# Attention input projection on raw x: the norm vector in the weights, the root behind, query latents first

## The chip, the cores and the metric

The kernel runs as one program on one core of a Trainium2 chip. A core has a matrix engine (TensorE, PE in the rows), three engines for the other work (VectorE is DVE, ScalarE is ACT, GpSimd is POOL), a queue processor (SyncE, SP), and 16 DMA engines that move data between the chip's memory (HBM) and the core's SBUF. Matmul results land in 8 PSUM banks. The engines run side by side and wait for each other through semaphores. The metric is the device time of one execution in microseconds (us); lower is better.

## What is computed

A two-layer decoder trunk over 256 tokens of width 1024, all in float32. Layer 0 is latent attention and a dense SwiGLU, layer 1 is a gated recurrence and a mixture of eight experts, then a final norm. The change is in the first step of layer 0:

```python
def rms_norm(x, g):
    y = x * lax.rsqrt(jnp.mean(x * x, axis=-1, keepdims=True) + EPS)
    return y * g

hn = rms_norm(h, mix_norm[0])                 # h is x, 256 x 1024
proj = hn @ w_in                              # 1024 x 672
c_q, c_kv, k_r = proj[:384], proj[384:640], proj[640:672]     # of the last axis
q = rms_norm(c_q, q_norm_g) @ w_q_up          # 384 x 1536, 16 heads of 64 + 32
kv = rms_norm(c_kv, kv_norm_g) @ w_kv_up      # 256 x 2048, 16 heads of 64 + 64
qr, kr = apply_rope(q[64:96], cos, sin), apply_rope(k_r, cos, sin)
# then causal attention with keys [kn, kr], where kr is the same for all heads
```

## The kernel before

**Precision.** A float32 product is made from three matmuls (`mm3`, L251 to L255) on operands that are split in a high and a low part of type float32r. So each weight chunk is loaded to `w_raw`, ScalarE writes its high part to `w_hi` (`split_hi`, L204 to L212), VectorE writes the rest to `w_lo` (`split_lo`, L214 to L220), and only then TensorE may use it. `w_raw` has 6 slots, `w_hi` and `w_lo` have 3. A slot of `w_raw` comes free at the low split (`lo_ready`), a slot of `w_hi`/`w_lo` when TensorE has used its chunk (`chunk_used`), so chunk c can be split only after chunk c-3 has been used.

**Chunks of the start.** Chunks 0 to 2 are `mla_w_in` (rows in blocks of 128: 2, 3 and 3 blocks, 672 columns each), 3 to 5 are `mla_w_q_up` (1536 columns), 6 and 7 `mla_w_kv_up` (2048), 8 to 11 `mla_w_o`. SyncE loads them all in that order through one queue (L516 to L532).

**Start of the program.** x arrives in `h`, two tiles of 128 tokens. ScalarE squares and sums each tile and takes the root (`norm_act`, L285 to L299), VectorE takes the reciprocal and multiplies x by it and by the norm vector `gain`, which is broadcast over 128 partitions (`norm_dve`, L309 to L321). TensorE transposes the result with the identity (`transpose_pe`), ScalarE and VectorE split it into `hnT_hi` and `hnT_lo`. Then TensorE makes the latents, chunk by chunk: for each chunk both token tiles and both parts, the query latents (384 columns, banks 4 and 5) and the key/value latents with the rotary key (288 columns, banks 6 and 7), L849 to L870.

**Behind the latents.** VectorE multiplies the query latents by `qg` into `cqv` (L714), TensorE transposes them (L877), they are split into `cT_hi`, `cT_lo` (L595, L720), and the product with `w_q_up` runs (L886 to L906). The row roots of both latents come from squares (L589, L603) and are applied later. VectorE computes the rotation angles (L693 to L708) and ScalarE their sine and cosine (L579 to L582). The rotary key is rotated (L743 to L762), transposed, copied to `krT` by ScalarE (L611), and GpSimd copies it to the rows of all 16 heads in `kT` (L559). The kn product (L908 to L920) needs chunk 7 split. The attention itself reads `kT` from L938 on.

**What sets the order.** The order on each engine is written by hand. Every engine does its instructions strictly in the order of its block, and each wait stands in front of one instruction and holds back all behind it. Lines of the loops behind the attention are not touched.

Of the kernel before, what the change touches and what calls it, by code (L numbers as in the profile page):

```python
# [34 lines left out]
P = 128  # L35
# [77 lines left out]
def trunk(nc, w, out):  # L113
# [5 lines left out]
    def sem(name):  # L119
        return ctx.enter_context(nc.semaphore(name))  # L120

    with ctx:
# [316 lines left out]
        with ph:  # L439
# [10 lines left out]
            halfpi = sb("halfpi", [P, 1], where=ph)  # L450
            mask = sb("mask", [P, 3 * P], where=ph)
# [42 lines left out]
            krT_ready = sem("krT_ready")  # L494
            kr_spread = sem("kr_spread")
# [21 lines left out]
            def _(sp):  # L517
# [3 lines left out]
                load_chunk(0)  # L521
                load_chunk(1)
# [4 lines left out]
                for c in range(2, RAW):  # L527
                    load_chunk(c)
# [6 lines left out]
            def _(pool):  # L535
# [16 lines left out]
                for b in (0, 2):  # L552
# [6 lines left out]
                nc.gpsimd.tensor_copy(kT[NOPE:QD, :, :],  # L559
                                      krT[NOPE:QD, :].unsqueeze(1).broadcast_to([ROPE, HEADS, SEQ])  # L560
                                      ).then_inc(kr_spread, 1)

            @block.scalar
            def _(act):
                load_gain(0, "mix_norm", 0)
                act.wait_ge(const_ready, 1)
                warm_sqrt()
                for t in range(TT):
                    norm_act(0, t, lambda t, n: act.wait_ge(x_loaded[t], 16))
                split_hi(0)  # L570
                for t in range(TT):
                    transpose_act(0, 0, t)
                for c in range(1, 3):
                    split_hi(c)
                load_gain(1, "ffn_norm", 0)
                split_hi(3)
# [8 lines left out]
                split_hi(4)  # L585
# [12 lines left out]

                cT_act(0)
                cT_act(1)  # L600
                act.wait_ge(chunk_used, C_IN + N_IN)
# [4 lines left out]
                nc.scalar.activation(rms[:], ss[:], ACT.Sqrt).then_inc(cq_rms, 1)  # L606
# [75 lines left out]
            def _(dve):  # L682
                for t in range(TT):
                    norm_dve(0, t)
                split_lo(0)
                for t in range(TT):
                    transpose_dve(0, 0, t)
                for c in range(1, 3):
                    split_lo(c)
                split_lo(3)  # L690
# [19 lines left out]
                split_lo(4)  # L710
# [6 lines left out]
                def cT_dve(b):  # L717
# [6 lines left out]

                cT_dve(0)
                cT_dve(1)

                dve.wait_ge(cq_squared, 2 * TT)
                sv = ss[:, :].rearrange("p (t a) -> p a t", a=2)
                nc.vector.tensor_scalar(sv[:, 0, :], sv[:, 0, :], 1.0 / QL, EPS, ALU.mult, ALU.add)  # L730
                nc.vector.tensor_scalar(sv[:, 1, :], sv[:, 1, :], 1.0 / KVL, EPS, ALU.mult, ALU.add
                                        ).then_inc(cq_ms, 1)
# [24 lines left out]
                for t in range(TT):  # L757
                    kr = bank[6 + t][:, KVL:KVL + ROPE].rearrange("p (a b) -> p a b", a=1)
                    last = rotate(krp[:, t:t + 1, NOPE:QD], kr, t, 1)
                    if t + 1 < TT:  # L760
                        dve_link(last)
# [82 lines left out]
            def _(pe):  # L844
                pe.wait_ge(const_ready, 2)
                transpose_pe(0, 0, 0)
                transpose_pe(0, 0, 1)

                for c, (k0, k1) in enumerate(IN_ROWS):  # L849
                    chunk_here(C_IN + c)  # L850

                    def latents(t, part):
                        n0, n1 = ((0, QL), (QL, MLA_IN))[part]
                        transposed(0, t, (k1 - 1) // 4)
                        for kt in range(k0, k1):
# [1320 lines left out]
```

## Time and profile before

| | us |
|---|---|
| time before, median of 3 runs | 1505.37 |
| lowest and highest of them | 1503.89, 1506.86 |
| the profiled execution's own time | 1503.19 |
| its span in the trace | 1501.4 |
| TensorE busy | 1456.5 (97% of the span) |
| VectorE busy | 1152.8 (77%) |
| ScalarE busy | 1001.6 (67%) |
| GpSimd busy | 32.5 (2%) |

The page also divides the span in 40 slices of 37.5 us and gives the busy share of each in tenths:

```profile
PE   6889999999999899999999999999999999999997
DVE  5575555545576588889889888888898888888997
ACT  5665444334565567787787777777777778777775
DMA  9313888555653279999999999999999999999993
```

The first slice is the start of the program up to 37.5 us. In it TensorE is busy for six tenths and the DMA engines for nine. A share over the whole span says little of such a stretch, so the stretch is read by its own rows. In the trace a row's start is counted from the start of the span, so 1.8 us of the execution's own time lie around the span.

### The profile page before, as it was taken

The numbers are of one execution on the slowest core, as the hardware profiler recorded it, in microseconds if no ns is written. First come the engines' busy times: TensorE is split into PE (matmuls) and PEld (weight loads), VectorE is DVE, ScalarE is ACT, GpSimd is POOL, SyncE is SP. The second block draws the span as 40 slices with busy tenths as digits, with TensorE's granted clock in tenths as the row PEclk, the third lists the DMA queues.
The fourth block names the chain that finished last, engine by engine and source line by source line (L and its number), as shares of the span: only waits on it lengthen the run. The fifth ranks groups of instructions, "written<-read, shape, count | busy, mean of one in ns | idle before, by whom it ended". The sixth has DMA issues, their size and how long they took to land.

```text
span 1501.4 us, 19116 instructions
## 1 busy us (share of the span) xinstructions
PE 1456.5 (97%) x6972; PEld 1208.3 (80%) x6972; DVE 1152.8 (77%) x939; ACT 1001.6 (67%) x915; POOL 32.5 (2%) x74
## 2 busy tenths in 40 slices
PE   6889999999999899999999999999999999999997
PEld 6757888888997788878888888887887887888886
DVE  5575555545576588889889888888898888888997
ACT  5665444334565567787787777777777778777775
POOL 0000000000000020000000000000000000000100
PEclk9999999999999889999999999999999999999999
DMA  9313888555653279999999999999999999999993
GB/s 342 112 57 128 255 272 270 173 192 182 199 176 105 99 296 394 377 365 385 388 360 383 374 371 376 380 380 370 393 369 366 393 377 360 401 373 364 409 395 133
DMA packets 141375, 453.95 MB, mean 302 GB/s; under 512 B 10768, under 2 KB 11152, under 8 KB 141072
## 3 DMA queue, kind: packets, MB, share of 16 engines
q1 hardware_dynamic: 137232, 446.43, 80.9%
q0 software_dynamic: 1152, 4.19, 0.7%
q10 hardware_dynamic: 2944, 2.70, 0.6%
q8 instruction: 30, 0.49, 0.1%
q14 instruction: 17, 0.14, 0.0%
HBM read 438.61 MB, written 14.68 MB: 302 GB/s over the span
## 4 chain that ended last, share of the span: by engine, by line
PE 89%; DVE 6%; ACT 2%; issue 2%; DMA 0%; DVEq 0%; ACTq 0%
PE bank L253 28%; PE bank L255 27%; PE bank L254 27%; DVE w_lo L218 3%; PE bank L2089 2%; ACT w_hi L211 1%; PE bank L2034 0%; DVE hnT_lo L345 0%; DVE cqv L792 0%; PE bank L2046 0%; PE bank L1120 0%; PE bank L1534 0%; DVE hn L319 0%; PE bank L948 0%; PE bank L1529 0%
## 5 line engine op out<-in xcount | busy, mean ns | idle before, releaser
L218 DVE TENSOR_TENSOR w_lo<-w_raw,w_hi 128x2048 fp32r<-128x2048 f32 (+1 forms) x407 | 929.5, 2288 | 242.6 <-ACT w_hi L211 242.5
L211 ACT ACTIVATE w_hi<-w_raw 128x2048 fp32r<-128x2048 f32 (+1 forms) x407 | 777.5, 1914 | 312.1 <-PE bank L255 308.1
L253 PE MATMUL bank<-w_hi,xT_hi 128*128 128x512 f32 x896 | 352.9, 394 | 5.5 <-DVE w_lo L218 5.5
L255 PE MATMUL bank<-w_hi,xT_lo 128*128 128x512 f32 x896 | 349.1, 390 | 0.0
L254 PE MATMUL bank<-w_lo,xT_hi 128*128 128x512 f32 x896 | 348.9, 389 | 0.0
L253 PEld LDWEIGHTS bank<-w_hi,xT_hi 128*128 128x128 f32 x896 | 168.2, 188 | 44.7 <-DVE w_lo L218 11.1
L255 PEld LDWEIGHTS bank<-w_hi,xT_lo 128*128 128x128 f32 x896 | 168.2, 188 | 35.6
L254 PEld LDWEIGHTS bank<-w_lo,xT_hi 128*128 128x128 f32 x896 | 168.3, 188 | 33.8
L253 PE MATMUL bank<-w_hi,hT_hi 128*128 128x512 f32 x448 | 176.5, 394 | 0.0
L255 PE MATMUL bank<-w_hi,hT_lo 128*128 128x512 f32 x448 | 174.7, 390 | 0.0
L254 PE MATMUL bank<-w_lo,hT_hi 128*128 128x512 f32 x448 | 174.4, 389 | 0.0
L253 PE MATMUL bank<-w_hi,hnT_hi 128*128 128x512 f32 (+2 forms) x384 | 150.0, 391 | 3.1 <-DVE w_lo L218 1.7
L255 PE MATMUL bank<-w_hi,hnT_lo 128*128 128x512 f32 (+2 forms) x384 | 148.0, 385 | 0.0
L254 PE MATMUL bank<-w_lo,hnT_hi 128*128 128x512 f32 (+2 forms) x384 | 148.0, 385 | 0.0
L255 PEld LDWEIGHTS bank<-w_hi,hT_lo 128*128 128x128 f32 x448 | 84.1, 188 | 17.9
L254 PEld LDWEIGHTS bank<-w_lo,hT_hi 128*128 128x128 f32 x448 | 84.2, 188 | 17.0
L253 PEld LDWEIGHTS bank<-w_hi,hT_hi 128*128 128x128 f32 x448 | 84.1, 188 | 16.8
L253 PEld LDWEIGHTS bank<-w_hi,hnT_hi 128*128 128x128 f32 x384 | 72.8, 189 | 18.6 <-DVE w_lo L218 3.7
L255 PEld LDWEIGHTS bank<-w_hi,hnT_lo 128*128 128x128 f32 x384 | 72.7, 189 | 14.0
L254 PEld LDWEIGHTS bank<-w_lo,hnT_hi 128*128 128x128 f32 x384 | 72.9, 190 | 13.2
L1817 ACT ACTIVATE hT_hi<-bank 128x512 fp32r<-128x512 f32 x56 | 33.0, 589 | 26.8 <-PE bank L2089 26.8
L253 PE MATMUL bank<-w_hi,hidT_hi 128*128 128x512 f32 x112 | 43.8, 391 | 0.0
(297 smaller groups left out, 1216.3 us busy)
## 6 DMA issues: line engine op xcount, KB each, us to landing
w_raw<-in_moe_w_gate SPq DMA_DIRECT2D x112, 1024.0 KB, 6.9
w_raw<-in_moe_w_up SPq DMA_DIRECT2D x112, 1024.0 KB, 7.0
w_raw<-in_moe_w_down SPq DMA_DIRECT2D x112, 1024.0 KB, 6.9
w_raw<-in_hgrn_w_in SPq DMA_DIRECT2D x16, 1024.0 KB, 5.5
w_raw<-in_ffn_w_gate SPq DMA_DIRECT2D x14, 1024.0 KB, 7.6
w_raw<-in_ffn_w_up SPq DMA_DIRECT2D x14, 1024.0 KB, 7.1
w_raw<-in_ffn_w_down SPq DMA_DIRECT2D x14, 1024.0 KB, 4.9
routed<-zero SPq DMA_DIRECT2D x11, 512.0 KB, 9.9
```

Source lines behind the costliest of these rows:

```text
L211: nc.scalar.activation(w_hi[:, c % SPLIT, 0:n], w_raw[:, c % RAW, 0:n], ACT.Copy).then_inc(hi_ready, 1)
L218: nc.vector.tensor_tensor(w_lo[:, c % SPLIT, 0:n], w_raw[:, c % RAW, 0:n], w_hi[:, c % SPLIT, 0:n].bitcast(F32), ALU.subtract).then_inc(lo ...
L253: nc.tensor.matmul(o, a[0], b[0], start=start, stop=False)
L254: nc.tensor.matmul(o, a[0], b[1], start=False, stop=False)
L255: return nc.tensor.matmul(o, a[1], b[0], start=False, stop=stop)
L1817: nc.scalar.activation(hT_hi[:, HT[b], :, :], bank4(T_[b % 2]), ACT.Copy).then_inc(hT_hi_ready, 1)
L2089: last = nc.tensor.transpose(bank[T_[b % 2]][:, j * P:(j + 1) * P], hid2[:, b % 2, j * P:(j + 1) * P], ident[:])
```

## The change

- The latents are made from raw x. The transposes read `h` as it lands, and `norm_dve` and its product into `hn` are gone from this place. The squares and the root of x are still computed, behind the splits of chunks 0 to 2, and their reciprocal `rx` is applied behind the projection: its square goes into the roots of the latents, and `rx` into the rotary key (`krs`).
- The norm vector is loaded as one value per weight row (`gcol`, 128 x 8, each element 4 bytes, on ScalarE's queue) and multiplied into the weights of chunks 0 to 2 in the splits themselves, one instruction for each block of 128 rows (`split_in_hi`, `split_in_lo`). The broadcast `gain` load of 512 KB is gone.
- The loads go x tile 0, chunk 0, x tile 1, chunk 1, chunk 2, and the three small loads after that.
- The latents go all query parts first, over all three chunks, then the key/value parts. `chunk_used` is counted in the second pass, and the transposes of the query latents stand inside it, after its second chunk. The splits of chunks 3 and 4 move behind the squares of the query latents and behind their transposes' copies.
- The copy of the rotary key to all heads is a DMA issued by GpSimd in place of a GpSimd instruction.

```diff
+            def split_in_hi(c):
+                nc.scalar.wait_ge(raw_loaded[c % RAW], 16)
+                k0, k1 = IN_ROWS[c]
+                for k in range(k0, k1):
+                    part = slice((k - k0) * MLA_IN, (k - k0 + 1) * MLA_IN)
+                    last = nc.scalar.activation(w_hi[:, c % SPLIT, part], w_raw[:, c % RAW, part], ACT.Copy,
+                                                scale=gcol[:, k:k + 1])
+                last.then_inc(hi_ready, 1)
+
+            def split_in_lo(c):
+                nc.vector.wait_ge(hi_ready, c + 1)
...
+                    last = nc.vector.scalar_tensor_tensor(
+                        w_lo[:, c % SPLIT, part], w_raw[:, c % RAW, part], gcol[:, k:k + 1],
+                        w_hi[:, c % SPLIT, part].bitcast(F32), ALU.mult, ALU.subtract)
+                last.then_inc(lo_ready, 1)
...
                 for t in range(TT):
                     nc.sync.dma_start(h[:, t, :], w["x"][0, t * P:(t + 1) * P, :]).then_inc(x_loaded[t], 16)
-                load_chunk(0)
-                load_chunk(1)
+                    load_chunk(t)
+                load_chunk(2)
...
-                nc.gpsimd.tensor_copy(kT[NOPE:QD, :, :],
-                                      krT[NOPE:QD, :].unsqueeze(1).broadcast_to([ROPE, HEADS, SEQ])
-                                      ).then_inc(kr_spread, 1)
+                nc.gpsimd.dma_start(kT[NOPE:QD, :, :],
+                                    krT[NOPE:QD, :].unsqueeze(1).broadcast_to([ROPE, HEADS, SEQ])
+                                    ).then_inc(kr_spread, 16)
...
-                nc.vector.tensor_scalar(sv[:, 0, :], sv[:, 0, :], 1.0 / QL, EPS, ALU.mult, ALU.add)
...
+                nc.vector.scalar_tensor_tensor(sv[:, 0, :], sv[:, 0, :], 1.0 / QL, rx2[:], ALU.mult, ALU.mult)
...
-                nc.vector.reciprocal(rstd[:], rms[:]).then_inc(rc_ready, 1)
-                dve.wait_ge(rc_ready, 1)
+                dve_link(nc.vector.reciprocal(rstd[:], rms[:]))
+                rv = rstd[:, :].rearrange("p (t a) -> p t a", a=2)
+                nc.vector.tensor_tensor(rv, rv, rx[:, :].unsqueeze(2).broadcast_to([P, TT, 2]), ALU.mult
+                                        ).then_inc(rc_ready, 1)
+                for t in range(TT):
+                    nc.vector.tensor_scalar(krs[:, t, :], bank[6 + t][:, KVL:KVL + ROPE], rx[:, t:t + 1], None,
+                                            ALU.mult).then_inc(rc_ready, 1)
...
+                for part in range(2):
+                    n0, n1 = ((0, QL), (QL, MLA_IN))[part]
+                    for c, (k0, k1) in enumerate(IN_ROWS):
+                        if part == 0:
+                            chunk_here(C_IN + c)
...
+                        if part == 1:
+                            last.then_inc(chunk_used, 1)
+                        if (part, c) == (1, 1):
+                            pe.wait_ge(cn_ready, TT)
+                            c_transposes(0)
+                            c_transposes(1)
+                    if part == 0:
+                        last.then_inc(cq_done, 1)
```

ScalarE from the start of the program to the split of chunk 4, before (`raw_loaded` is a chunk's load, `nT_done` the transposes of x, `red_ready` the reduced angles, `cn_ready` the query latents times `qg`):

```order
L433 DMA gain<-in_mix_norm 128x1024
...
L298 ACTIVATE rms<-ss,eps 128x1 [waits ms_ready]
L211 ACTIVATE w_hi<-w_raw 128x1344 [waits raw_loaded0]
L339 ACTIVATE hnT_hi<-bank 128x4x128 [waits nT_done] x4
L211 ACTIVATE w_hi<-w_raw 128x2016 [waits raw_loaded1]
L211 ACTIVATE w_hi<-w_raw 128x2016 [waits raw_loaded2]
L433 DMA gain<-in_ffn_norm 128x1024
L211 ACTIVATE w_hi<-w_raw 128x1536 [waits chunk_used,raw_loaded3]
L579 ACT_TABLE_LOAD
L579 ACTIVATE sin<-turns 128x32 [waits red_ready]
...
L211 ACTIVATE w_hi<-w_raw 128x1536 [waits chunk_used,raw_loaded4]
L589 ACTIVATE q_sb,ss<-bank 128x384 [waits cn_ready] x2
```

and now:

```order
L589 DMA gcol<-in_mix_norm 128x8x1
...
L339 ACTIVATE hnT_hi<-bank 128x4x128 [waits nT_done] x2
L506 ACTIVATE w_hi<-w_raw,gcol 128x672 [waits raw_loaded0,gain_loaded0]
...
L506 ACTIVATE w_hi<-w_raw,gcol 128x672 [waits raw_loaded2]
L506 ACTIVATE w_hi<-w_raw,gcol 128x672 x2
L433 DMA gain<-in_ffn_norm 128x1024
L294 ACTIVATE hn,ss<-h 128x512 [waits x_loaded0] x2
...
L604 ACT_TABLE_LOAD
L604 ACTIVATE sin<-turns 128x32 [waits red_ready]
...
L613 ACTIVATE q_sb,ss<-bank 128x384 [waits cn_ready] x2
L211 ACTIVATE w_hi<-w_raw 128x1536 [waits chunk_used,raw_loaded3]
```

The first split now waits for `gcol` too, the squares of x stand behind the splits of chunks 0 to 2, and the splits of chunks 3 and 4 have moved from ahead of the squares of the query latents to behind them.

VectorE between the splits of chunk 2 and the query latents' low part, before:

```order
L218 TENSOR_TENSOR w_lo<-w_raw,w_hi 128x2016 [waits hi_ready] x2
L218 TENSOR_TENSOR w_lo<-w_raw,w_hi 128x1536 [waits hi_ready]
L693 CAST posf<-pos_i 128x2 [waits small_loaded]
...
L218 TENSOR_TENSOR w_lo<-w_raw,w_hi 128x1536 [waits hi_ready]
L714 TENSOR_TENSOR cqv<-bank,qg 128x384 [waits cq_done]
L714 TENSOR_TENSOR cqv<-bank,qg 128x384
L720 TENSOR_TENSOR cT_lo<-bank,cT_hi 128x512 [waits cT_hi_ready]
```

and now:

```order
L515 SCALAR_TENSOR_TENSOR w_lo<-w_raw,gcol,w_hi 128x672 [waits hi_ready]
L515 SCALAR_TENSOR_TENSOR w_lo<-w_raw,gcol,w_hi 128x672 x2
L718 TENSOR_TENSOR ss<-ss 128x1 [waits sq_done]
...
L723 TENSOR_TENSOR rx<-rx 128x2 [waits rx_ready]
L726 CAST posf<-pos_i 128x2 [waits small_loaded]
...
L746 TENSOR_TENSOR cqv<-bank,qg 128x384 [waits cq_done]
L746 TENSOR_TENSOR cqv<-bank,qg 128x384
L218 TENSOR_TENSOR w_lo<-w_raw,w_hi 128x1536 [waits hi_ready]
L752 TENSOR_TENSOR cT_lo<-bank,cT_hi 128x512 [waits cT_hi_ready]
```

The root of x now stands between chunk 2 and the angles, and the low split of chunk 3 stands directly ahead of `cT_lo`, where that of chunk 4 was two places earlier.

## Rows read from the trace of the kernel before

**Rows 1.** Busy us (instructions) PE, PEld, DVE, ACT, POOL; clock; DMA share; GB/s.

```profile
17.80:31.00 13.20, 12.87 (x84) 12.64 (x82) 8.10 (x14) 7.15 (x10) 0.00 (x0) 1.00 1.03 400
...
600.00:700.00 100.00, 99.26 (x450) 81.70 (x450) 86.88 (x48) 77.36 (x54) 0.00 (x0) 1.00 0.99 372
```

**Rows 2.** Timeline of TensorE: start, duration, and in brackets the idle time before.

```profile
13.87 0.66 PE L253 MATMUL bank<-w_hi,hnT_hi 128*128 128x384 f32 x1 [0.85 <-DVE hnT_lo L345]
...
17.37 0.52 PE L253 MATMUL bank<-w_hi,hnT_hi 128*128 128x384 f32 x1
17.69 0.42 PE L254 MATMUL bank<-w_lo,hnT_hi 128*128 128x384 f32 x1
...
18.13 0.34 PE L253 MATMUL bank<-w_hi,hnT_hi 128*128 128x384 f32 x1
18.31 0.34 PE L254 MATMUL bank<-w_lo,hnT_hi 128*128 128x384 f32 x1
...
33.67 0.47 PE L253 MATMUL bank<-w_hi,cT_hi 128*128 128x512 f32 x1 [1.57 <-DVE cT_lo L720]
...
49.56 0.39 PE L253 MATMUL bank<-cT_hi,w_hi 128*128 128x256 f32 x1 [2.67 <-DVE w_lo L218]
```

**Rows 3.** The chain that ended last, 0 to 50 us: start, duration, what.

```profile
0.77 5.32 DMA h<-in_x
...
28.48 1.76 DVE w_lo L218
...
32.55 1.03 DVE cT_lo L720 x2
...
45.58 3.94 DVE w_lo L218
```

**Rows 4.** Timelines of VectorE and GpSimd around the copy of the rotary key.

```profile
40.08 2.29 DVE L218 TENSOR_TENSOR w_lo<-w_raw,w_hi 128x2048 fp32r<-128x2048 f32 x1 [1.90 <-ACT w_hi L211]
...
43.75 3.61 POOL L559 COPY kT<-krT 32x4096 f32<-32x4096 f32 x1 [40.38 <-ACT krT L611]
```

**Rows 5.** Timeline of ScalarE up to 32 us.

```profile
13.55 1.88 ACT L211 ACTIVATE w_hi<-w_raw 128x2016 fp32r<-128x2016 f32 x1
...
16.49 1.89 ACT L211 ACTIVATE w_hi<-w_raw 128x2016 fp32r<-128x2016 f32 x1 [1.06 <-DMA w_raw<-in_mla_w_in]
...
26.98 1.47 ACT L211 ACTIVATE w_hi<-w_raw 128x1536 fp32r<-128x1536 f32 x1
30.74 0.49 ACT L589 ACTIVATE q_sb<-bank 128x384 f32<-128x384 f32 x1 [2.29 <-DVE cqv L714]
...
31.59 0.20 ACT L589 ACTIVATION_READ_ACCUMULATOR q_sb<-bank 128x1 f32 x1
```

**Rows 6.** VectorE: L319 by tile (min/median/max ns), then its timeline.

```profile
L319 DVE SCALAR_TENSOR_TENSOR hn<-h,rstd,gain x4: 745/748/752, 8.2 to 10.9; 128x512 f32<-128x512 f32 x4
...
7.48 0.16 DVE L312 TENSOR_TENSOR ss<-ss 128x1 f32<-128x1 f32 x1 [7.35 <-ACT hn L294]
...
10.04 0.17 DVE L315 RECIPROCAL rstd<-rms 128x1 f32<-128x1 f32 x1 [0.36 <-ACT rms L298]
...
22.92 0.16 DVE L693 CAST posf<-pos_i 128x2 f32<-128x2 int32 x1
...
24.64 0.18 DVE L708 TENSOR_SCALAR turns<-turns 128x32 f32<-128x32 f32 x1
```

**Rows 7.** DMA issues: how many, KB each, median us to landing.

```profile
w_raw<-in_mla_w_in SPq DMA_DIRECT2D x2, 1008.0 KB, 10.6
...
lbs<-in_hgrn_lower_bounds ACTq DMA_DIRECT2D x2, 4.0 KB, 3.4
```

**Rows 8.** DMA queues from 20 to 21 us: packets, MB, share of 16 engines.

```profile
q10 hardware_dynamic: 57, 0.23, 61.2%
q1 hardware_dynamic: 311, 0.13, 46.0%
```

**Rows 9.** Timeline of TensorE: first reader of the spread rotary key.

```profile
70.27 0.39 PE L938 MATMUL bank<-kT,qT 96*128 96x128 f32 x2
```

More of the change, by code:

```diff
@@ L450, in trunk @@
             halfpi = sb("halfpi", [P, 1], where=ph)
+            gcol = sb("gcol", [P, KD], where=ph)
+            rx = sb("rx", [P, TT], where=ph)
+            rx2 = sb("rx2", [P, TT], where=ph)
+            krs = sb("krs", [P, TT, ROPE], where=ph)
             mask = sb("mask", [P, 3 * P], where=ph)
@@ L526, in _ @@
                 nc.sync.dma_start(kvg[:], w["mla_kv_norm"].broadcast_to([P, KVL])).then_inc(small_loaded, 16)
-                for c in range(2, RAW):
+                for c in range(3, RAW):
                     load_chunk(c)
@@ L682, in _ @@
             def _(dve):
-                for t in range(TT):
[L684 to L690, printed above, removed]
+                dve.sem_inc(hn_ready, 2 * TT)
+                transpose_dve(0, 0, 0)
+                dve.wait_ge(gain_loaded[0], 16)
+                split_in_lo(0)
+                transpose_dve(0, 0, 1)
+                split_in_lo(1)
+                split_in_lo(2)
+                for t in range(TT):
+                    dve.wait_ge(sq_done, t + 1)
+                    nc.vector.tensor_tensor(ss[:, 2 * t:2 * t + 1], ss[:, 2 * t:2 * t + 1],
+                                            ss[:, 2 * t + 1:2 * t + 2], ALU.add).then_inc(ms_ready, 1)
+                    dve.wait_ge(rms_ready, t + 1)
+                    nc.vector.reciprocal(rx[:, t:t + 1], rms[:, t:t + 1]).then_inc(rx_ready, 1)
+                dve.wait_ge(rx_ready, TT)
+                nc.vector.tensor_tensor(rx2[:], rx[:], rx[:], ALU.mult).then_inc(rx_ready, 1)
                 dve.wait_ge(small_loaded, 48)
@@ L757, in _ @@
                 for t in range(TT):
-                    kr = bank[6 + t][:, KVL:KVL + ROPE].rearrange("p (a b) -> p a b", a=1)
-                    last = rotate(krp[:, t:t + 1, NOPE:QD], kr, t, 1)
+                    last = rotate(krp[:, t:t + 1, NOPE:QD], krs[:, t:t + 1, :], t, 1)
                     if t + 1 < TT:
@@ L845, in _ @@
                 pe.wait_ge(const_ready, 2)
[L846 to L855, printed above, removed]
[L856 to L870 removed]
+                for t in range(TT):
+                    pe.wait_ge(x_loaded[t], 16)
+                    for g in range(2):
+                        for j in range(4):
+                            col = (4 * g + j) * P
+                            last = nc.tensor.transpose(bank[2 * t + g][:, j * P:(j + 1) * P],
+                                                       h[:, t, col:col + P], ident[:])
+                        last.then_inc(nT_done, 1)
                 def c_transposes(b):
@@ L976, in _ @@
                     if u == HEADS // 2 - 3:
-                        pe.wait_ge(kr_spread, 1)
+                        pe.wait_ge(kr_spread, 16)
                         pe.wait_ge(kn_copied, HEADS // 2)
```

58 lines of the change are left out of this document (28 added, 30 removed).

## The prediction

> **What bounds the kernel now.** I read the busy time by stretches first. From 600 to 700 us TensorE is busy for 99.26 of 100 us, beside a DMA share of 0.99 [rows 1]. The long part of the kernel is thus paced by TensorE, and the change doesn't touch it. What the change can give is a shift: everything behind it waits on semaphores alone, so whatever its stretch saves should arrive at the end undiminished. The loads behind are gated by the splits (`lo_ready`), so they shift too, and the high DMA share is no fixed floor.
>
> So the sum needs two marks. They are the start of the query product, 33.67 us, and the start of the kn product, 49.56 us. TensorE stood idle for 1.57 us ahead of the first, for `cT_lo`, and for 2.67 us ahead of the second, for the low split of chunk 7 [rows 2]. The chain of waits says what lies ahead of them: x lands at 0.77 + 5.32 = 6.09 us, and much later come a low split at 28.48, `cT_lo` at 32.55 and the split of chunk 7 at 45.58 [rows 3]. In between TensorE is busy for 12.87 of 13.20 us [rows 1]: once the latents begin, they fill it.
>
> TensorE starts slowly. At 17.37 two matmuls of 384 columns start 0.32 us apart, at 18.13 only 0.18 [rows 2]. By columns per us these are its levels of 1.2 and 2.4 GHz, though the view's clock column says 1.00 throughout [rows 1].
>
> **Part one: up to the query product.** Before, the latents had to wait for the root and the product with `gain`. Now the chain is load, split, split. I follow it.
>
> *Loads.* Chunk 2 was there at 16.49, since ScalarE waited 1.06 us for it [rows 5]. Then x, `gain`, the small loads and chunks 0 to 2 (4.65 MB by the shapes) had gone ahead or with it. Now it is 3.80 MB. At 400 GB/s [rows 1] the 0.85 MB less are 2.1 us: 14.4. It may be up to 1 us earlier, because the small packets also no longer stand ahead of it. I take 13.7, bounds 13.0 and 14.4. Chunk 1 has 0.52 MB less ahead: it had landed by 13.55 [rows 5], and I put it at 10.6 now.
>
> *Splits.* A high split of three blocks is three instructions in place of one of 1.88 us [rows 5]; with two more starts I take 2.0. A low split of a block is a two-tensor operation with a per-partition factor. L319 is just that, 748 ns for 512 elements [rows 6]. The plain split of 2048 takes 2.29 us [rows 4] and that of 1536 takes 1.76 [rows 3], so an element costs 1.04 ns. A block of 672 is then 0.75 + 160 x 1.04 ns = 0.91 us alone, some 0.83 in a row: 2.55 for three blocks, 1.75 for two. In place of 2.26 for the plain one (1.04 ns x 2016 and 0.16) this is 0.3 us more a chunk.
>
> *VectorE's line.* x tile 0 lands by 6.1 at the latest, and I estimate its transposes and high parts done by 7.4. Chunk 0's high split of two blocks (1.35) and low split (1.75) end near 10.5; that is TensorE's start, where before it was 13.87 [rows 2]. Chunk 1: high split 10.6 to 12.6, low split to 15.2. Chunk 2: high split 13.7 to 15.7, low split to 18.3.
>
> *Root of x.* It now stands in that line. From the first addition at 7.48 to the second reciprocal's start at 10.04 [rows 6] it is 2.56, with that reciprocal and `rx2` 2.95. The angles follow, 22.92 to 24.64 + 0.18 = 1.90 us [rows 6]: they end at 18.3 + 2.95 + 1.9 = 23.15. Until ScalarE had done sine, cosine and both table loads it took from 24.82 to 26.98 [rows 5], 2.16: 25.3. The squares of the query latents, 30.74 to 31.59 + 0.20 [rows 5], are 1.05: 26.35. These pieces were hidden under TensorE's latents before. They now are the path, and the cover that I count on is gone.
>
> *Chunk 3.* Its splits now follow the squares: high 1.47 [rows 5] and low 1.76 [rows 3], to 29.6. `cT_lo` follows with 1.03 [rows 3]. The query product starts at **30.7**, 3.0 us earlier than 33.67.
>
> *TensorE beside it.* From 10.5: 12 matmuls at 0.32 (3.8), chunk 1 from 15.2 and chunk 2 from 18.3 at 0.175 each, 3.2 a chunk. The query part ends at 21.5, needed by VectorE at 23.15: 1.6 us of slack. The second pass, 48 matmuls of 288 columns at 0.131 (288/384 of 0.175), takes 6.3 and the six transposes 0.9: ends at 28.7, or 29.5 if it waits for `cqv`; 1.2 us of slack or more. The order "query first" costs nothing and gives nothing by itself, since other work is later than TensorE.
>
> **Part two: from the query to the kn product.** Before it was 49.56 - 33.67 = 15.89 us. Chunk 6 and 7 still wait for slots that the query product frees. The extra `krs` and `rstd` operations (three of some 0.2 us) stand ahead of the low splits of chunks 5 and 6, which have over 1 us of cover by the product of chunk 1 of the three. What does change is the split of chunk 7. It took 3.94 us [rows 3], where the one of chunk 6, the same shape, took 2.29 [rows 4]. GpSimd's copy ran from 43.75 to 47.36 [rows 4], and 47.36 + 2.29 = 49.65 is just the split's end. So VectorE stood still until the copy was over. With the copy gone this is worth 3.94 - 2.29 = **1.65 us**. Bounds: 0, if the DMA that replaces it blocks VectorE alike, and 1.65. I take 1.65, as the row's end fits a block by the copy alone.
> The Trainium skill bears on the DMA itself ("SBUF — State Buffer", section "SBUF: two separate sides"): VectorE and GpSimd share a port pair by an exclusive lock, and a DMA from GpSimd needs that pair to write its descriptors. By it the DMA could wait for VectorE but a two-input operation wouldn't wait for it, so the sum would keep its 1.65 us; the trace shows only the lock of the copy.
>
> The DMA may be slow without cost. The spread key is first read at 70.27 [rows 9], 26 us after it can be issued, where the slowest loads here take 10.6 [rows 7]. Later waits (rotation, v, scores) shift with the kn product.
>
> **Sum.** 3.0 + 1.65 = 4.65; I take 0.15 off for the finer starts. Gain **4.5 us**. The profiled execution, 1503.19 with a span of 1501.4, would become 1498.7, its span 1496.9. It is 2.2 us under the median; from the median 1505.37 the same gain gives **1500.9**. Bounds of the known terms: chunk 2 at 13.0 gives 0.6 more (then chunk 1's low split ends last), at 14.4 it gives 0.7 less. So 3.6 to 5.4, with 0.5 for the median: 1499.5 to 1502.3.
>
> **Rivals.**
>
> *A, `gcol` comes late.* It is 1024 elements of 4 bytes, 64 for each DMA engine, on ScalarE's queue, and the first split waits for it. The nearest row is `lbs`, two loads of the same form: 3.4 us to landing [rows 7], so 4.2. But there the other queue was almost empty. If every element waits for one packet of SyncE's queue, 64 turns of 0.11 us (2.7 KB at 400/16 GB/s) to 0.16 us (4 KB) are about 7.8 us: it lands at 0.77 + 3.0 + 7.8 = 11.6. VectorE's line is 9.4 us from there to the end of chunk 2's low split (1.35 + 1.75 + 1.2 + 2 x 2.55), so anything past 18.3 - 9.4 = 8.9 counts: 2.7 us. Gain 1.8: **1503.6**. Against it: from 20 to 21 us one queue moved 57 big packets and the other 311, mostly of 32 bytes, at shares of 61% and 46% [rows 8]. Tiny packets pass in bunches of five and more a turn.
> The Trainium skill speaks for this rival ("DMA: Bandwidth & Descriptors", "Queues, rings and completion order"): an engine drains a bunch of typically 9 to 17 descriptors of one ring before it turns to the next. As an estimate from that page, 64 are four to seven turns with as many big ones between, some 3 to 16 us, so it could land on either side of 8.9.
>
> *B, no relief for VectorE.* The DMA's work on GpSimd holds up the split as the copy did. Gain 2.85: **1502.5**.
>
> *C, given back.* The start is earlier but some later wait ends at the same time. The DMA share of 0.99 [rows 1] speaks for it, the gating by `lo_ready` against. **1505.4**.
>
> *D, the other side: TensorE stays at 1.2 GHz.* Its start is now cut by waits for chunk 1 (0.9 us) and chunk 2. Before, it rose between 17.69 and 18.13 [rows 2], 3.9 us after its start at 13.87 and without a pause. If it stays low through both passes, 36 matmuls cost 0.145 more each and 48 cost 0.109: 10.4 us, against 1.6 us of slack. The query product would start near 39.5, 5.8 later than before, less 1.65: **1509.5**. It decides from 6 us of extra time on, some 41 matmuls of 384 columns at the low clock. Against it: TensorE is busy for more than four fifths of that stretch.
>
> **How the numbers follow.** Forecast 0.64 (nearly all of it faster by over 0.2%, which is 3.0 us and about what a measurement of this kernel can tell from no change). A 0.15, of which a third ends faster. B 0.08, half of it faster. C 0.05. D and other losses 0.05, a gain above 5.9 us 0.03. Faster: 0.62 + 0.05 + 0.04 + 0.03 = 0.74; slower 0.05; within 0.2%: 0.21. The range takes in the forecast, B and most of A: 1499.2 to 1504.0; C, D and the larger gain stay out.
>
> **What would show it.** Right: chunk 2's high split starts between 13 and 14.4; the low one ends by 18.5; the query product starts near 30.7 behind `cT_lo`; the split of chunk 7 takes 2.29; the kn product starts near 45.0. Wrong: ScalarE's first split waits for `gcol` past 8.9 (A), the split of chunk 7 is longer than 2.4 (B), the kn product is early and the experts' loop is not (C), matmuls of 384 columns 0.32 us apart after 19 us (D). If the squares of the query latents wait for TensorE and not for ScalarE's tables, my reading of the slack is wrong.

## The result, and the profile after

Measured was a median of 1497.69 us (4 executions, 1496.92 to 1499.53) beside 1504.63 for the kernel before on the same chip: a ratio of 0.9948, 95% interval 0.9933 to 0.9963. That is 3.2 us under the forecast of 1500.9. With the further series told below, the medians are 1498.35 (all 15 executions of after) and 1505.5 (121 of before, from those series alone), 7.2 us apart; within one series, where both ran on the same chip, they are 6.9, 7.0 and 6.7 us apart. So the change is worth some 7 us where 4.5 was forecast. One of the 12 executions of kernel 3 took 5117.79 us, for a reason that isn't known, and counts as slow. The profiled execution of after took 1499.53 us with a span of 1497.7.

Timeline of TensorE of the kernel after (columns as in [rows 2]), which answers to [rows 2, 9]:

```profile
10.82 0.69 PE L253 MATMUL bank<-w_hi,hnT_hi 128*128 128x384 f32 x1 [0.29 <-DVE w_lo L515]
...
13.61 0.34 PE L254 MATMUL bank<-w_lo,hnT_hi 128*128 128x384 f32 x1
13.78 0.34 PE L255 MATMUL bank<-w_hi,hnT_lo 128*128 128x384 f32 x1
16.06 0.49 PE L253 MATMUL bank<-w_hi,hnT_hi 128*128 128x384 f32 x1 [1.94 <-DVE w_lo L515]
...
18.27 0.52 PE L254 MATMUL bank<-w_lo,hnT_hi 128*128 128x384 f32 x1
18.59 0.52 PE L255 MATMUL bank<-w_hi,hnT_lo 128*128 128x384 f32 x1
...
30.88 0.29 PE L255 MATMUL bank<-w_hi,hnT_lo 128*128 128x288 f32 x1
31.01 0.40 PE L253 MATMUL bank<-w_hi,cT_hi 128*128 128x512 f32 x1
...
45.37 0.39 PE L253 MATMUL bank<-cT_hi,w_hi 128*128 128x256 f32 x1 [0.96 <-DVE w_lo L218]
...
66.06 0.39 PE L978 MATMUL bank<-kT,qT 96*128 96x128 f32 x2
```

The two marks, the starts of the query product and of the kn product, moved from 33.67 to 31.01 and from 49.56 to 45.37. The query product waits for nothing here: TensorE itself is the last, busy with its second pass until 31.01. The reason stands further up. It reached 2.4 GHz (0.17 us between starts at 13.61), waited 1.94 us for chunk 1, and soon after was back at 1.2 GHz (0.32 us between starts at 18.27). The view by stretches shows that as a granted clock of 0.57:

```profile
16.00:20.00 4.00, 3.94 (x14) 3.94 (x15) 2.77 (x6) 2.51 (x9) 0.00 (x0) 0.57 1.02 421
20.00:31.00 11.00, 11.00 (x78) 11.00 (x78) 5.96 (x18) 8.46 (x17) 0.00 (x0) 1.00 0.89 326
```

Timeline of ScalarE of after, where [rows 5] stood:

```profile
7.30 1.60 ACT L506 ACTIVATE w_hi<-w_raw,gcol 128x672 fp32r<-128x672 f32 x2
...
13.57 0.86 ACT L506 ACTIVATE w_hi<-w_raw,gcol 128x672 fp32r<-128x672 f32 x1 [0.18 <-DMA w_raw<-in_mla_w_in]
14.34 1.58 ACT L506 ACTIVATE w_hi<-w_raw,gcol 128x672 fp32r<-128x672 f32 x2
...
23.64 1.28 ACT L283 ACT_TABLE_LOAD   x1
...
25.04 0.47 ACT L613 ACTIVATE q_sb<-bank 128x384 f32<-128x384 f32 x1
```

The first split didn't wait for `gcol`; chunk 2 landed at 13.57; the squares of the query latents wait for the table load ahead of them. VectorE (answering to [rows 4, 6]) and GpSimd:

```profile
13.43 5.10 DVE L515 SCALAR_TENSOR_TENSOR w_lo<-w_raw,gcol,w_hi 128x672 fp32r<-128x672 f32 x6 [1.46 <-ACT w_hi L506]
18.45 0.15 DVE L718 TENSOR_TENSOR ss<-ss 128x1 f32<-128x1 f32 x1
...
24.20 1.02 DVE L746 TENSOR_TENSOR cqv<-bank,qg 128x384 f32<-128x384 f32 x2 [1.32 <-PE bank L255]
27.48 1.76 DVE L218 TENSOR_TENSOR w_lo<-w_raw,w_hi 128x1536 fp32r<-128x1536 f32 x1 [2.26 <-ACT w_hi L211]
29.25 1.02 DVE L752 TENSOR_TENSOR cT_lo<-bank,cT_hi 128x512 fp32r<-128x512 f32 x2
...
43.02 2.29 DVE L218 TENSOR_TENSOR w_lo<-w_raw,w_hi 128x2048 fp32r<-128x2048 f32 x1 [1.65 <-ACT w_hi L211]
```

```profile
41.80 0.89 POOL L583 DMA_DIRECT2D kT<-krT  x1 [38.41 <-ACT krT L637]
```

`cT_lo` was ready at 30.27, and the split of chunk 7 takes 2.29 us beside GpSimd's DMA, where it took 3.94 beside the copy [rows 3, 4]. The DMA issues (as [rows 7]):

```profile
kT<-krT POOLq DMA_DIRECT2D x1, 512.0 KB, 8.5
...
gcol<-in_mix_norm ACTq DMA_DIRECT2D x1, 4.0 KB, 4.8
```

**Where the time went.** I follow five points through three traces of each kernel: the first of each, and one more from each of two later series. Times of before and then of after:

| point | before | after | means apart |
|---|---|---|---|
| query product | 33.67, 33.69, 33.86 | 31.01, 30.28, 30.25 | 3.2 |
| kn product | 49.56, 49.55, 49.70 | 45.37, 44.71, 44.67 | 4.7 |
| first residual add | 127.08, 129.33, 129.50 | 122.89, 122.23, 122.15 | 6.2 |
| last add of the recurrence | 513.54, 515.79, 516.64 | 510.89, 508.73, 509.36 | 5.7 |
| execution's own time | 1503.19, 1503.98, 1508.05 | 1499.53, 1497.10, 1500.04 | 6.2 |

Up to the kn product the gain is 4.7 us. Some 1.5 us more come up between it and the first residual add, where no line was changed. The first pair of traces shows neither (4.19 at both points). The experiments were about this rest.

The first residual add ends layer 0's attention, and the recurrence is in layer 1. "Means apart" is the mean of three traces of before less that of three of after, so it has a spread of its own.

### The profile page after: what moved, and what is told of

It reads as the page before. It is cut to its first block, busy times and chain, and to the rows that moved or that the text cites. A ratio compares the mean times of both kernels' runs of the same rounds, so it can differ in the third digit from the quotient of the medians.

```text
span 1497.7 us, 19128 instructions
## 1 busy us (share of the span) xinstructions
PE 1457.7 (97%) x6972; PEld 1209.0 (81%) x6972; DVE 1150.4 (77%) x944; ACT 1003.0 (67%) x920; POOL 32.0 (2%) x74
## 4 chain that ended last, share of the span: by engine, by line
PE 90%; DVE 5%; ACT 2%; issue 2%; DMA 0%; DVEq 0%; SPq 0%; ACTq 0%
PE bank L253 28%; PE bank L255 28%; PE bank L254 28%; DVE w_lo L218 2%; PE bank L2129 2%; ACT w_hi L211 1%; DMA h<-in_x 0%; DVE cqv L832 0%; PE bank L2086 0%; PE bank L1160 0%; PE bank L1574 0%; PE bank L1554 0%; DVE hnT_lo L345 0%; PE bank L2074 0%; PE bank L1569 0%
```

## The experiments

Unless a kernel is said to be made from before, it is made from after. They ran in five series, each on one chip with before beside them: kernels 1 to 4 (before had a median of 1505.6), 5 to 8 (1505.75), 9 to 12 (1505.47), 13 to 16 (1505.71), 17 and 18 (1505.04).

**1. After once more.** No edit.

> The changed kernel unaltered, in more runs. In the two profiles the kn product starts 4.2 us earlier (49.56 to 45.37), yet the medians stood 6.9 us apart. Theory 1 (the change gives 4.2 us, the rest is the TensorE clock in later stages, which differs from run to run): 1500.4 if before is again near 1504.6, the difference of the medians between 3 and 6 us, and within one kernel the time falls as the granted clock of the run rises. Theory 2 (the change also makes later stages faster): again 6.5 to 7.5 us apart, at equal granted clocks.

Measured: 1498.61, ratio 0.9953 (0.9937 to 0.9969). That is 7.0 us apart, as theory 2 has it, but not at equal clocks: the mean granted clock is 0.9923 beside 0.9912, as theory 1 has it. In its trace TensorE is at 1.2 GHz through all of chunk 0 (0.32 us between starts up to 14.53) and at 2.4 GHz right behind the wait for chunk 1 (0.17 us at 16.71), where in the first trace it rose earlier, waited and fell back:

```profile
14.21 0.52 PE L254 MATMUL bank<-w_lo,hnT_hi 128*128 128x384 f32 x1
14.53 0.52 PE L255 MATMUL bank<-w_hi,hnT_lo 128*128 128x384 f32 x1
...
16.54 0.33 PE L255 MATMUL bank<-w_hi,hnT_lo 128*128 128x384 f32 x1
16.71 0.34 PE L253 MATMUL bank<-w_hi,hnT_hi 128*128 128x384 f32 x1
...
30.28 0.47 PE L253 MATMUL bank<-w_hi,cT_hi 128*128 128x512 f32 x1 [0.61 <-issue]
44.71 0.39 PE L253 MATMUL bank<-cT_hi,w_hi 128*128 128x256 f32 x1 [0.96 <-DVE w_lo L218]
```

Then `cT_lo` is last and TensorE has 0.61 us of slack. So the query product starts 0.7 us later in the trace with the low clock at 16 to 20 us.

**2. The copy back.**

```diff
-                nc.gpsimd.dma_start(kT[NOPE:QD, :, :],
+                nc.gpsimd.tensor_copy(kT[NOPE:QD, :, :],
```

> The changed kernel with one part undone: the rotary key is spread by the GpSimd copy again, not by a DMA. Theory (the copy blocks VectorE's split of chunk 7): that split takes 3.9 us and not 2.29, the kn product starts 1.7 us later than 45.37, the time is 1.7 us above the changed kernel. Rival (the split was long for another reason): split 2.3 us, no difference.

Measured: 1502.02, ratio 0.9972 (0.9962 to 0.9983): 3.4 us slower than after in the same series. VectorE's timeline:

```profile
42.88 3.93 DVE L218 TENSOR_TENSOR w_lo<-w_raw,w_hi 128x2048 fp32r<-128x2048 f32 x1 [1.65 <-ACT w_hi L211]
```

Of the 3.4 us the split explains 1.65. In this trace TensorE also loses its clock directly behind the 2.59 us that it waits for the split: it runs at 0.54 from 46.86 to 50.5, and the stretch from the kn product to the first residual add takes 79.04 us in place of 77.52.

**3. The DMA alone**, the same line changed the other way in the kernel before.

> The kernel before with this one part alone: the rotary key is spread by a DMA from GpSimd. Theory: the split of chunk 7 falls from 3.93 to 2.29 us, the kn product starts at 47.9 in place of 49.56, 1.65 us less time than before. Rival (the DMA blocks VectorE as the copy did): 3.9 us and no difference.

Measured: 1502.08, ratio 0.9977 (0.9965 to 0.9989): 3.5 us faster than before. The split of chunk 7 takes 2.29 here too, from 45.40 on. So it does in all 11 traces that have the DMA, beside 3.93 or 3.94 in all 9 that have the copy: the 1.65 us of the split are shown from both sides. GpSimd's row of the DMA ends 0.3 us before the split begins in all 11 (42.69 and 43.02 in the first), so the runs show that the split no longer meets work of GpSimd, and not what a DMA issued beside it would do. The two halves of the change also add up: 3.6 us without the DMA (2) and 3.5 by the DMA alone, beside 7.0 for both (1). But each half is worth more than its marks (1.65 and some 3).

**4. Everything later.** A memset of `kT` on GpSimd, for which SyncE's and ScalarE's first DMA wait, holds the start back by 3.57 us.

```diff
+                nc.gpsimd.memset(kT[:], 0.0).then_inc(go, 1)
...
+                nc.sync.wait_ge(go, 1)
...
+                act.wait_ge(go, 1)
```

> The changed kernel with nothing but a later start: GpSimd fills a large tile (about 4 us) before anything is loaded. It tells whether a shift of the start arrives at the end whole. Theory: every mark up to the first layer's end is later by the fill, and the time is 4 us above the changed kernel, give or take the 1 to 2 us by which single runs differ. Rival (a later stage has a fixed pace and swallows part of it): marks behind the start differ by the fill, those of the experts' loop by clearly less.

Measured: 1502.32, ratio 0.9976 (0.9967 to 0.9985): 3.7 us for 3.57. What is late at the start is late at the end, here about one for one.

**5. Both gaps filled, in before.** Transposes whose result nobody reads keep TensorE busy in its waits ahead of the query product (10) and of the kn product (17).

```diff
+                for _ in range(10):
+                    nc.tensor.transpose(bank[3][:, 0:P], ident[:], ident[:])
...
+                pe.wait_ge(krT_ready, 1)
+                for _ in range(17):
+                    nc.tensor.transpose(bank[7][:, 0:P], ident[:], ident[:])
```

> The kernel before, with TensorE kept busy by transposes of the identity into unused banks in its two gaps, ahead of the query product (10) and ahead of the kn product (17). Nothing of the work is earlier by it. So far each kernel's profile shows low-clock stretches at other places, and the medians of before lie 2 us further above the changed kernel than the marks of the profiles say. Theory 1 (in part of the executions the clock falls during or after the long gaps, and the change shortens both): the median falls by 1 to 2 us from 1505.6, the kn product still starts near 49.6. Rival (what differs from run to run lies in later stages): median unchanged within 0.5.

Measured: 1503.35, ratio 0.9987 (0.9978 to 0.9996): 2.4 us faster with the marks 0.35 us earlier.

**6. Busy from the start, in before**: 44 such transposes ahead of the first real one and 4 behind it.

```diff
+                for _ in range(44):
+                    nc.tensor.transpose(bank[7][:, 0:P], ident[:], ident[:])
                 transpose_pe(0, 0, 0)
```

> The kernel before, with TensorE kept busy by 44 transposes of the identity while x is loaded and normalized. In the profile of before the first matmuls of the latents run at the low level up to 17.9 us, and TensorE has no gap until 30.4. Theory (TensorE paces the latents, and its slow start is in the sum of before): latents at the high level from the first on, the query product starts 2 us earlier, at 31.7, and the median is 2 to 3 us under 1505.6. Rival (the clock is late anyway, or other engines pace): no change.

Measured: 1506.2, ratio 1.0006 (0.9997 to 1.0015). TensorE is at 2.4 GHz from 7.3 us on and then waits 1.77 us for `cqv`; the query product starts at 33.24, 0.4 us earlier. So most of the low clock of the start was hidden in before.

**7. After, kept busy**: 12 and 11 transposes ahead of x's tiles, 20 ahead of chunk 1, 7 ahead of the kn product.

```diff
+                    for _ in range((12, 11)[t]):
+                        nc.tensor.transpose(bank[7][:, 0:P], ident[:], ident[:])
```

> The changed kernel with TensorE kept busy by transposes of the identity while it waits for x, for x's second tile, for chunk 1 and for the kn product. In two profiles of the changed kernel the query product started at 31.01 (low clock again from 16.4 to 19.8) and at 30.28 (high from 15.2 on, start set by cT_lo). Theory: the start is 30.3 in every execution, the median is 0.5 to 1.5 us under 1498.6 and the spread smaller. Rival (the clock has no part in the changed kernel): no change.

Measured: 1499.16, ratio 0.9961 (0.9947 to 0.9974): no gain over after (1498.6), marks 30.25 and 44.64.

**8. Before once more**, a trace.

> The kernel before, unaltered, for a second profile of it. Theory 1: a low-clock stretch shows up beside or behind one of its two gaps (30 to 34 us, 47 to 50 us) or the low start lasts past 17.9, and the layer's end comes later than in the first profile by 0.5 to 2 us. Rival: marks up to the end of layer 0's attention as in the first profile.

Measured: 1503.98. Its kn product starts at 49.55, as in the first trace, but the first residual add is 2.25 us later, at 129.33. In between, the view by stretches (span, TensorE's busy time, clock, DMA share, GB/s) has:

```profile
76.00:83.00 7.00, 6.13 (x20) 0.51 0.00 0
```

The same stretch of the first trace of before:

```profile
76.00:83.00 7.00, 5.49 (x31) 1.00 0.00 0
```

So the trace that I predicted from was one in which the attention stage kept its clock.

**9. The copy back, with its gap filled**, as 17 transposes on top of kernel 2.

```diff
+                pe.wait_ge(krT_ready, 1)
+                for _ in range(17):
+                    nc.tensor.transpose(bank[7][:, 0:P], ident[:], ident[:])
```

> The changed kernel with the GpSimd copy back (as in e2) and TensorE kept busy by 17 transposes of the identity in the gap ahead of the kn product, which the copy makes 2.6 us long. In e2 the kn product started 1.5 us later than in the changed kernel, but the median rose by 3.4 us, and its profile shows the low clock from 47.3 to 50.7. Theory (the copy costs 1.65 us by its wait and the rest by the clock that falls after the long gap): kn product again at 46.9, median near 1500.3, 1.7 us under e2. Rival (the other 1.7 us come from something else than TensorE's idle time): 1502.0 as e2.

**10. The kn gap filled, in before**: the same lines there.

> The kernel before with only the gap ahead of the kn product filled (17 transposes), the gap ahead of the query product left. With both filled (e5) the median fell by 2.4 us. Theory (the long gap is the one that costs): near 1503.8, most of the 2.4 us. Rival (the first gap, 1.57 us, costs as much): near 1504.6, half of it.

Measured: 9 gave 1501.01 (ratio 0.9971, 0.996 to 0.9981), 1.0 us under kernel 2, which ran in another series with a ratio of 0.9972; 10 gave 1505.11 (0.9999, 0.999 to 1.0008). Filling this gap buys little or nothing, so it doesn't explain the rest, and the trace of 10 has the low clock at 76 us as 8 has. Kernel 5, which fills the gap ahead of the query product as well, was 2.4 us faster; that gap alone was not filled in any run.

**11. The order undone**: the latents chunk by chunk again, both parts of each, transposes behind.

```diff
-                for part in range(2):
-                    n0, n1 = ((0, QL), (QL, MLA_IN))[part]
-                    for c, (k0, k1) in enumerate(IN_ROWS):
+                for c, (k0, k1) in enumerate(IN_ROWS):
+                    for part in range(2):
+                        n0, n1 = ((0, QL), (QL, MLA_IN))[part]
```

> The changed kernel with the order of the latents undone: per chunk both parts, as before, the transposes of the query latents behind all latents. Prediction's step (query first gives nothing by itself, since TensorE is not last): query product starts at 30.3 to 31, time as the changed kernel. Theory after the result (TensorE was last in the changed kernel's first profile): the query part now ends only 4 us later, near 28, so that cqv, the squares, the split of chunk 3 and cT_lo all move back, the query product starts near 34 and the time is 3 us above the changed kernel.

Measured: 1501.27, ratio 0.9973 (0.9963 to 0.9984): 2.7 us slower than after. VectorE now waits for TensorE before `cqv`:

```profile
25.18 1.02 DVE L746 TENSOR_TENSOR cqv<-bank,qg 128x384 f32<-128x384 f32 x2 [2.27 <-PE bank L255]
```

Against trace 1 of the changed kernel this is 2.4 us later; `cT_lo` (29.91 against 29.16) and the query product (31.03) are 0.75 later, the kn product 2.3 (46.99). The other 1.5 us are the clock. TensorE is now done long before `cT_lo` and idle for 2.85 us, and begins the query product at 1.2 GHz, 0.43 us between starts where it takes 0.23 at 35.44:

```profile
31.03 0.47 PE L253 MATMUL bank<-w_hi,cT_hi 128*128 128x512 f32 x1 [2.85 <-issue]
...
34.08 0.63 PE L255 MATMUL bank<-w_hi,cT_lo 128*128 128x512 f32 x1
34.51 0.63 PE L253 MATMUL bank<-w_hi,cT_hi 128*128 128x512 f32 x1
```

From the query to the kn product it takes 15.96 us, in trace 1 14.43. Of the 20 traces 8 have 1.57 us or more idle there and two of these (this and kernel 16's) lose 1.5 to 1.6 us this way; the 12 with 0.67 or less don't.

**12. `gcol` late**: the same load on SyncE's queue behind chunk 1.

```diff
-                nc.scalar.dma_start(gcol[:], w["mix_norm"][0:1, :].rearrange("l (k p) -> p (l k)", p=P),
+                nc.sync.dma_start(gcol[:], w["mix_norm"][0:1, :].rearrange("l (k p) -> p (l k)", p=P),
```

> The changed kernel with gcol loaded on SyncE's queue behind chunk 1, in place of ScalarE's queue at the start. It measures rival A's price: what a late gcol costs. It should land near 11.5 in place of 5.6. The prediction said that everything past 8.9 counts fully: the last low split of chunk 2 ends 2.6 us later than 18.5. By the profile of the changed kernel the slack is smaller, 0.8 us past 7.3: 3.4 us later, the query product at 33.7, the time 3 us above the changed kernel.

Measured: 1501.67, ratio 0.9975 (0.9964 to 0.9986). ScalarE's and VectorE's timelines:

```profile
10.84 1.60 ACT L506 ACTIVATE w_hi<-w_raw,gcol 128x672 fp32r<-128x672 f32 x2 [4.01 <-DMA gcol<-in_mix_norm]
```

```profile
15.67 5.07 DVE L515 SCALAR_TENSOR_TENSOR w_lo<-w_raw,gcol,w_hi 128x672 fp32r<-128x672 f32 x6 [0.18 <-ACT w_hi L506]
```

The low splits end at 20.7 in place of 18.5, and the kn product starts at 46.89, 2.2 us after that of kernel 1, for a `gcol` at 10.8. From rival A's break-even of 8.9 it would be 1.9, so that line of work was sized well up to the mark. The median is 3.1 us over that of kernel 1.

**13 to 16. Smaller late starts.** The memset of kernel 4 over 4, 8 and 12 of 16 heads, and over 8 in before (`L539` there).

```diff
+                nc.gpsimd.memset(kT[:, 0:4, :], 0.0).then_inc(go, 1)
```

> The changed kernel, everything started about 0.9 us later (a memset of a quarter of `kT` on GpSimd, for which SyncE and ScalarE wait; 3.57 us for the whole of it in the run with the 3.57 us late start). Two theories of where the 2 to 2.5 us come from that the medians show beyond the 4.2 to 4.9 us of the marks. One: which later stage loses TensorE's clock for some us hangs on where the stages lie after the start, so that a shift of the start can cost more or less than itself; then time minus shift is not one number over this run and the next two, and may be up to 2.3 us off 1498.6. Rival: what is lost to the clock is the same whatever the shift, so this run's median is 1498.6 + 0.9 = 1499.5.

> The changed kernel, everything started about 1.8 us later. One: the clock's losses hang on where the stages lie, so the median is off 1500.4 by up to 2.3 us; the product that makes the key norms would start at about 46.5 us, and the stretch from there to the first residual add takes 77.5 us where TensorE keeps its clock in it and up to 79.8 where not. Rival: 1498.6 + 1.8 = 1500.4.

> The changed kernel, everything started about 2.7 us later. One: off 1501.3 by up to 2.3 us; since the late start of 3.57 us measured 1502.3, what is over of a loss would show here or there. Rival: 1498.6 + 2.7 = 1501.3.

> The kernel before, everything started about 1.8 us later. One: if the kernel before pays for where its attention stage lies after its start (75 to 83 us, 2.25 us lost), moving it by 1.8 us may give some of that back: about 1505.3, no later than the kernel before. Rival: 1505.5 + 1.8 = 1507.3.

Measured: 1500.41, 1501.20 and 1501.89, and for before 1508.18. Against the 1498.6 of kernel 1, starts that are 0.9, 1.8, 2.7 and 3.57 us late cost 1.8, 2.6, 3.3 and 3.7, and in before 1.8 costs 2.5. So no shift gave any of its time back, as my theory had allowed. The rival, that each costs its own size, is nearer but low by up to 0.9 us. The trace of 16 shows a case: the query product is 1.45 us later than in the first trace of before, the kn product 3.0 (52.59), with TensorE at 1.2 GHz for the first part of the query product.

**17, 18. Each kernel once more.** No edit.

> The changed kernel once more. In seventeen traces so far the stretch from the key-norm product to the first residual add took 77.5 us where TensorE kept its clock in it, and 1.2 to 2.25 us more where not; where that product started before 46.5 us it was undisturbed in 5 of 5, where it started later it was disturbed in 8 of 13. Theory: the changed kernel starts it at 44.7 to 45.4 us, so this stretch is 77.5 us again, and the median 1498 to 1499. Rival: it is chance, and this trace has the same odds as the others.

> The kernel before once more. Theory: its product starts at 49.5 us, so the stretch to the first residual add is more likely than not disturbed (78.7 to 79.8 us), and the median is 1505.5, its mean granted clock lower than the changed kernel's by 0.001 to 0.002. Rival: no difference in the granted clock between the two, and the stretch is 77.5 us in both.

(Of the 13 traces that began it later 9 were disturbed, not 8.)

Measured: 1498.35, ratio 0.9955 (0.9941 to 0.9968), and 1505.68. The traces came out as the theory has it. After's stretch from the kn product to the first residual add (TensorE's and VectorE's timelines):

```profile
44.67 0.39 PE L253 MATMUL bank<-cT_hi,w_hi 128*128 128x256 f32 x1 [0.96 <-DVE w_lo L218]
```

```profile
122.15 1.28 DVE L415 TENSOR_TENSOR h<-h,bank 128x512 f32<-128x512 f32 x2 [1.14 <-PE bank L255]
```

This is 77.48 us. And before's, 79.80, with the place where the clock falls:

```profile
49.70 0.39 PE L253 MATMUL bank<-cT_hi,w_hi 128*128 128x256 f32 x1 [2.66 <-DVE w_lo L218]
...
74.74 0.52 PE L948 MATMUL bank<-ident,cqv 128*128 128x128 f32 x3 [1.32 <-DVE cqv L811]
...
77.02 0.90 PE L948 MATMUL bank<-ident,cqv 128*128 128x128 f32 x3 [1.11 <-DVE cqv L811]
77.72 0.64 PE L938 MATMUL bank<-kT,qT 96*128 96x128 f32 x2
```

```profile
129.50 1.29 DVE L415 TENSOR_TENSOR h<-h,bank 128x512 f32<-128x512 f32 x2 [1.14 <-PE bank L255]
```

Directly ahead of the fall stand the first heads, where TensorE waits 1.32 and 1.11 us for VectorE. After has the same waits, at 69.70 and 71.99 in kernel 17, and didn't lose its clock there in any of its three traces.

## Why the prediction was right and wrong

**Right.** The chains of both parts, but for TensorE's place beside part one. Chunk 2 landed at 13.57 (13.7), its low split ended at 18.5 (18.3), the squares of the query latents waited for ScalarE's tables as put (25.04, forecast 25.3), `cT_lo` was ready at 30.27 or 30.2 (30.7), and the query product started at 30.3 in two traces and 31.0 in the third. The split of chunk 7 takes 2.29, shown alone by kernels 2 and 3. The kn product started at 45.37, 44.71 and 44.67 (45.0). So the sum of 4.5 us measured 4.2 to 4.9 at the mark that it was made for. The small surplus is part one's: the root of x took 2.5 us and not 2.95 (18.45 to 20.99, where the angles start), and the later pieces fit to 0.2 us in all.

**Rival A's disproof** stands: `gcol` landed in 4.8 us. The estimate from the Trainium skill ("DMA: Bandwidth & Descriptors", "Queues, rings and completion order") was 3 to 16 us, and the trace agrees with its short end. **Rival B** is refuted by the split of 2.29. The Trainium skill's lock between VectorE and GpSimd ("SBUF — State Buffer", "SBUF: two separate sides") agrees with the copy, which held VectorE up (3.93); what it says of a DMA's descriptors no run here shows, since the split begins after GpSimd's row of the DMA. **C** is refuted by the late starts, since a start 3.57 us late is 3.7 us late at the end. **D** happened in small: in the first trace TensorE did fall back to 1.2 GHz after its wait for chunk 1, from 16.4 to 19.8 and not for both passes, which is 0.7 us at the query product.

**Wrong, first: the step from the marks to the median.** I wrote that "whatever its stretch saves should arrive at the end undiminished" and "from the median 1505.37 the same gain gives 1500.9", with 0.5 us of room. That takes everything behind the kn product as identical in both kernels. It isn't: it was 77.5 us to the first residual add in all traces of after, and 79.8 in two of three of before. The stages behind have the same instructions, but lie elsewhere in time, and TensorE's clock doesn't fall in the same places. My one trace of before was one without the loss, and at 1503.19 it was 2.3 us under the median of the 121; I saw a difference of 2.2 us to the median and asked only how to carry the sum over, not what the slower executions had in them. This was the term of the sum that was missing: 1.5 us in the mean of three traces each.

Two things back it. In the 20 traces of all kernels, the stretch from the kn product to the first residual add took 77.5 us in all 6 that began it before 46.5 us, and 1.2 to 2.3 us longer in 10 of the 14 that began it later, always with a low clock in it. The line at 46.5 was drawn after 18 of them, and just beyond it two traces kept their clock (46.89, 46.99) and two lost it (46.67, 46.86). In eight of the ten the low clock falls between 73 and 84 us from the start, in kernels 2 and 16 directly behind the wait ahead of the kn product. Neither the DMA nor the copy decides it: kernel 9 has the copy and kept the clock, kernel 3 has the DMA and lost it (78.75). And the records of the series give each execution's mean granted clock: 0.9926 over the 15 of after, 0.9910 over the 121 of before. Among those of before, the 22 at 0.990 took 1506.5 on average and the 28 at 0.992 took 1504.4, so 0.001 goes with 1.0 us (over all of them too, though the 14 at 0.993 took 1505.1), and the 0.0016 between the kernels with 1.6 us. That is an association. That the position in time is the cause isn't shown: the late starts were to show it, and they give costs of 0.1 to 0.9 us above their own shift and nothing sharper, and filling gaps moved the time by 2.4 us (5), 1.0 (9) and 0.4 (10), which neither a theory of the kn gap nor one of positions fits. The cause of the falls stays open.

**Wrong, second: "the order 'query first' costs nothing and gives nothing by itself".** Undoing it (11) put the kn product back by 1.6 to 2.3 us and the median by 2.7. My slack of 1.2 us or more for TensorE left out the fall of its clock (0.7 us at the mark; in that trace `cqv` waited 1.32 us for TensorE, up to 24.20, where I had it ready at 21.5 and needed at 23.15), and that x's second tile now comes behind chunk 0 in the queue. The chain of waits of after shows what this does:

```profile
1.71 6.81 DMA h<-in_x
...
10.57 0.60 ACT hnT_hi L339
11.16 2.24 ACT w_hi L506 x3
13.43 2.59 DVE w_lo L515 x3
16.06 0.49 PE bank L253
```

The tile is there at 8.5 us, ScalarE's part of its transposes stands ahead of the high split of chunk 1, and chunk 1 is ready at 16.06 where I had 15.2. Measured slack was 0.6 us or none. The order keeps the wait for `cqv` short and the idle time ahead of the query product under 0.7 us, where in the trace without it 2.85 us stood idle and the clock fell too (11). The forecast sum was not hurt, since it was made for the kernel with the order.

**Still open**: of the 7.2 us between the medians of all series, 4.7 are at the kn product and 1.5 in the attention's clock. One us is in no mark. A part of it may be low clock in the query product, as in trace 16, in executions of before that no trace caught; that isn't shown. Single executions also differ later on, at a full clock: one trace of each kernel has a wait late in the experts that the others lack, TensorE's timeline of 17 and then of 18:

```profile
1404.47 0.50 PE L253 MATMUL bank<-w_hi,xT_hi 128*128 128x512 f32 x1 [1.81 <-DVE w_lo L218]
```

```profile
1412.42 0.50 PE L253 MATMUL bank<-w_hi,xT_hi 128*128 128x512 f32 x1 [2.04 <-DVE w_lo L218]
```

No kernel that ran was faster than after.

## What to carry to other kernels

When the sum is a few us, one trace of before is one draw: ask how its own time stands in the series, and give the difference a cause before carrying a sum to the median, since an untouched stage can take 2 us more in one execution than in another (here in two of three traces). A wide element-wise copy on GpSimd can hold up a two-input operation of VectorE until the copy ends (here 1.65 us); move it to a DMA when its reader is far behind (here 24 us). And an order that seems to give nothing may be what holds the slack of the engine beside the chain: compute that slack with the loads' real landing times and at the low clock as well.

## What the runs showed of the hardware

- TensorE's granted clock can fall in the middle of a stage: 0.51 from 76 to 83 us in trace 8, behind heads in which it waited 1.1 to 1.3 us. The same work kept 1.00 in the first trace of the same kernel. The first residual add is 2.25 us later there. It can also begin the query product at 1.2 GHz behind an idle time: 1.5 us behind 2.85 (11), 1.6 behind 1.57 (16), nothing behind 1.57 in the six other traces that have it.
- Being busy from 1.6 us on brings 2.4 GHz at 7.3 us in place of 17.9 (6), but not a shorter run: 1506.2, with a mean clock of 0.9895, lower than before's.
- 1024 elements of 4 bytes landed in 4.8 us beside a full queue; put behind chunk 1 on SyncE's own queue, the same load landed at 10.8 us, 8.1 after its issue.
